# Delta rule recurrence: order of the query products, state products, state updates and output copies

### Which function is being tuned?

```python
def step(state, xs):
    qd, kd, u_c, w_c, qk_c, gl = xs
    v_new = u_c - w_c @ state
    o = qd @ state + qk_c @ v_new
    state = state * jnp.exp(gl)[..., None, None] + jnp.einsum('bhck,bhcv->bhkv', kd, v_new)
    return state, o
```

### What does the change do?

On TensorE the loop over the four heads that issued state, query and output products head by head becomes three loops: all query products with the old state, then all state products, then all output products. On VectorE the state update in blocks after the first no longer waits for the head's output product (`o_mm`), only for its own state product. The output copies of a block move behind the subtractions of the next block, ahead of its state updates; the loop gets one more pass for the copies of the last block.

```diff
@@ -2313,18 +2313,20 @@
                                     pe.wait_ge(r_d, at3(rd, t - 1, r))
                                 pe.matmul(ps[r][:, P:2 * P], blk(lt(m), t), blk(rest_, r) if t else blk(G[:, 16 + m, :], t),
                                           start=True, stop=True).then_inc(v_mm, 1)
+                            for r in range(NR if t else 0):
+                                m = NR * rd + r
+                                pe.wait_ge(o_tok, at(rd, t - 1, r))
+                                pe.wait_ge(qd_p, m + 1)
+                                pe.matmul(ps[4 + r][:, 0:P], blk(G[:, m, :], t), blk(state, r), start=True, stop=False)
+                            for r in range(NR if t < TB - 1 else 0):
+                                pe.wait_ge(vn_d, at(rd, t, r))
+                                if t == 0:
+                                    pe.wait_ge(*((back_a, 2 * H8 + 2 * rd + r + 1) if r < 2 else (tok_d, H8 + 2 * rd + r - 1)))
+                                pe.matmul(ps[r][:, 2 * P:3 * P], kdec(r, t), blk(vnew, r), start=True, stop=True).then_inc(s_mm, 1)
                             for r in range(NR):
                                 m = NR * rd + r
                                 pe.wait_ge(vn_d, at(rd, t, r))
                                 if t == 0:
-                                    pe.wait_ge(*((back_a, 2 * H8 + 2 * rd + r + 1) if r < 2 else (tok_d, H8 + 2 * rd + r - 1)))
-                                if t < TB - 1:
-                                    pe.matmul(ps[r][:, 2 * P:3 * P], kdec(r, t), blk(vnew, r), start=True, stop=True).then_inc(s_mm, 1)
-                                if t:
-                                    pe.wait_ge(o_tok, at(rd, t - 1, r))
-                                    pe.wait_ge(qd_p, m + 1)
-                                    pe.matmul(ps[4 + r][:, 0:P], blk(G[:, m, :], t), blk(state, r), start=True, stop=False)
-                                else:
                                     pe.wait_ge(qkt_m, m + 1)
                                 pe.matmul(ps[4 + r][:, 0:P], blk(qkt(m), t), blk(vnew, r), start=t == 0, stop=True).then_inc(o_mm, 1)
 
@@ -2393,27 +2395,26 @@
                             for t in range(TB - 1):
                                 ins = nc.vector.tensor_scalar(kdec(r, t), blk(ps[4 + r], t), tab[:, EKD, t, m:m + 1], None, ALU.mult)
                             ins.then_inc(tok_d, 1)
-                        for t in range(TB):
-                            for r in range(NR if t else 0):
+                        for t in range(TB + 1):
+                            for r in range(NR if 0 < t < TB else 0):
                                 m = NR * rd + r
                                 dve.wait_ge(ks_mm, at3(rd, t - 1, r))
                                 nc.vector.scalar_tensor_tensor(out=blk(rest_, r), in0=ps[r][:, 0:P], scalar=tab[:, BEGC, t, m:m + 1],
                                                                in1=blk(G[:, 16 + m, :], t), op0=ALU.mult, op1=ALU.subtract).then_inc(r_d, 1)
+                            for r in range(NR if t else 0):
+                                m = NR * rd + r
+                                dve.wait_ge(o_mm, at(rd, t - 1, r))
+                                nc.vector.tensor_copy(blk(G[:, m, :], t - 1), ps[4 + r][:, 0:P]).then_inc(o_tok, 1)
                             for r in range(NR if t < TB - 1 else 0):
                                 m = NR * rd + r
                                 dve.wait_ge(s_mm, at3(rd, t, r))
                                 if t:
-                                    dve.wait_ge(o_mm, at(rd, t, r))
                                     nc.vector.scalar_tensor_tensor(out=blk(state, r), in0=blk(state, r), scalar=tab[:, EGL, t, m:m + 1],
                                                                    in1=ps[r][:, 2 * P:3 * P], op0=ALU.mult, op1=ALU.add).then_inc(s_d, 1)
                                 else:
                                     if rd:
                                         dve.wait_ge(o_mm, at(rd - 1, TB - 1, r))
                                     nc.vector.tensor_copy(blk(state, r), ps[r][:, 2 * P:3 * P]).then_inc(s_d, 1)
-                            for r in range(NR):
-                                m = NR * rd + r
-                                dve.wait_ge(o_mm, at(rd, t, r))
-                                nc.vector.tensor_copy(blk(G[:, m, :], t), ps[4 + r][:, 0:P]).then_inc(o_tok, 1)
 
                 @block.scalar
                 def _(act):
```

### What did one profiled run look like?

How to read it: one execution, slowest core, us unless ns; L and a number is a source line. 1 busy time by engine, 2 the same in 40 slices (tenths; PEclk the granted TensorE clock), 3 DMA queues, 4 the chain that set the end, 5 groups by cost and what they waited for, 6 DMA issues and landing times. The chain is left out here.

```text
span 2367.6 us, 29447 instructions
## 1 busy us (share of the span) xinstructions
PE 2215.1 (94%) x10830; PEld 1782.3 (75%) x10830; DVE 1132.6 (48%) x1813; ACT 827.9 (35%) x1375; POOL 388.4 (16%) x421
## 2 busy tenths in 40 slices
PE   7999999999899999998899999999999975899988
PEld 6888887666577888886788778876888865776657
DVE  5444324333346444324665444347477375655433
ACT  4322223443334222223422232145344532433453
POOL 2111003013423111001300010002100040014441
PEclk8999999999989999999999999999999985989999
DMA  5333333511023333332243336420433200243202
GB/s 139 109 97 97 89 98 77 102 45 46 18 72 95 101 92 94 96 94 65 76 115 91 87 70 112 88 51 12 122 98 99 63 1 1 72 92 64 50 17 70
DMA packets 359318, 182.07 MB, mean 77 GB/s; under 512 B 41925, under 2 KB 356014, under 8 KB 358830
## 3 DMA queue, kind: packets, MB, share of 16 engines
q1 hardware_dynamic: 359214, 180.69, 29.3%
HBM read 176.14 MB, written 4.52 MB: 76 GB/s over the span
## 5 line engine op out<-in xcount | busy, mean ns | idle before, releaser
L311 PE MATMUL ps<-xh,wh 128*128 128x512 f32 x1920 | 763.6, 398 | 7.1 <-DVE wl L278 4.2
L313 PE MATMUL ps<-xh,wl 128*128 128x512 f32 x1920 | 749.4, 390 | 0.0
L312 PE MATMUL ps<-xl,wh 128*128 128x512 f32 x1920 | 749.1, 390 | 0.0
L278 DVE TENSOR_TENSOR wl<-raw,wh 128x1024 fp32r<-128x1024 f32 x334 | 423.0, 1267 | 437.1 <-ACT wh L268 432.4
L268 ACT ACTIVATE wh<-raw 128x1024 fp32r<-128x1024 f32 x334 | 342.1, 1027 | 393.3 <-PE ps L313 349.1
L311 PEld LDWEIGHTS ps<-xh,wh 128*128 128x128 f32 x1920 | 361.3, 188 | 99.9 <-issue 18.2
L313 PEld LDWEIGHTS ps<-xh,wl 128*128 128x128 f32 x1920 | 361.3, 188 | 76.6
L312 PEld LDWEIGHTS ps<-xl,wh 128*128 128x128 f32 x1920 | 361.7, 188 | 74.4 <-issue 2.4
L456 PE MATMUL ps<-xh,wh 128*128 128x512 f32 x304 | 131.1, 431 | 26.0 <-ACT xh L391 15.9
L449 POOL TENSOR_TENSOR acc<-acc,sq 128x512 f32<-128x512 f32 x72 | 102.5, 1424 | 275.2 <-ACT sq L830 178.0
L311 PE MATMUL ps<-a_hi,wh 128*128 128x512 f32 x352 | 136.9, 389 | 0.0
(11 more groups left out here) (381 smaller groups left out, 2455.7 us busy)
## 6 DMA issues: line engine op xcount, KB each, us to landing
raw<-in_w_ffn_gate SPq DMA_DIRECT2D x44, 512.0 KB, 3.8
raw<-in_w_ffn_up SPq DMA_DIRECT2D x44, 512.0 KB, 3.8
raw<-in_w_ffn_down SPq DMA_DIRECT2D x32, 512.0 KB, 3.7
raw<-in_conv_w_in SPq DMA_DIRECT2D x32, 512.0 KB, 4.1
raw<-in_fox_w_in SPq DMA_DIRECT2D x32, 512.0 KB, 9.6
raw<-in_gdn_w_in SPq DMA_DIRECT2D x32, 512.0 KB, 4.2
raw<-in_w_in SPq DMA_DIRECT2D x24, 512.0 KB, 3.8
raw<-in_swa_w_in SPq DMA_DIRECT2D x32, 256.0 KB, 3.7
```

Of the source, the lines that this page charges most:

```text
L278: nc.vector.tensor_tensor(wl[s][:, 0:kb, :], raw[r][:, 0:kb, :], wh[s][:, 0:kb, :].bitcast(F32), ALU.subtract).then_inc(lo_done, 1)
L311: pe.matmul(o, wh[s][:, kb, :], x_hi, start=start, stop=False)
L312: pe.matmul(o, wh[s][:, kb, :], x_lo, start=False, stop=False)
L313: return pe.matmul(o, wl[s][:, kb, :], x_hi, start=False, stop=stop)
```

### What were the times without the change?

| what | value |
|---|---|
| median of 3 runs | 2368.11 us (2366.32 to 2368.26) |
| the profiled execution | 2369.3 us, its span 2367.6 us |
| mean granted TensorE clock | 0.958 |
| TensorE busy (PE) | 2215.1 us, 94% of the span |
| VectorE busy (DVE) | 1132.6 us, 48% |
| ScalarE busy (ACT) | 827.9 us, 35% |
| both rounds of the recurrence | about 2002.9 to 2042.9 us of the span |

### What was predicted before the run?

The loop between TensorE and VectorE was taken to bound the recurrence. Savings of 2.6 us a round, 5.2 us in two, less about 0.2 us at the end, took 5.0 us off 2368.1: 2363.1 us, range 2361.4 to 2365.6.

### Did it help?

The edit hardly moved the run time (-0.28%).

The changed kernel takes 2360.5 us (median of 10 runs, 2358.25 to 2364.62) against 2367.47 us before (10 runs, 2364.74 to 2371.21): 0.9972 of the time before, 95% interval 0.9963 to 0.9981. That is 7.0 us less, clear of the noise, and a gain 2 us larger than forecast. The profiled executions stand at 2360.39 us (span 2358.7) and 2369.3 us (span 2367.6).

A forecast was written before the change was run, and what follows sets the result against it.

The forecast's parts named there:

- The loop between TensorE and VectorE sets the pace, and four output copies stand in it.: Third block: four output copies (0.88 us) precede VectorE's subtractions; TensorE idles 0.56 us, then follows their pace.
- A full block takes 4.51 us.: Recurrence blocks after the first: 4.51 us each, saving 0.64 us in the second, 0.99 in the third, about that in the fourth.
- The second round loses 0.2 us at its end, where the squares trail the last copies: End of the second round: ScalarE's squares trail the last output copies, taking about 0.2 us off the gain.
- What the recurrence gains is the whole difference: 5.0 us off 2368.1 us.: Whole kernel: 2.6 us saved a round, 5.2 us in two, less about 0.2 us, gives 2363.1 us.
- The range.: Whole kernel time: 2361.4 to 2365.6 us around the forecast of 2363.1 us.
- The way to slower: Six blocks expose 0.88 us of copies before query products and updates: lose 10.6, gain 5.0, near 2373.7 us; slower chance 0.03.

### Why was the prediction wrong?

The main cause of the gain is the one that was predicted: four output copies stood in VectorE's queue ahead of the subtractions, behind updates that waited for the output products, and with the change the recurrence takes 39.6 us where it took 44.2 us. The time came out at 2360.5 us where 2363.1 us were forecast, below the range of 2361.4 to 2365.6 us. The step that failed is the rest of the program, which the forecast counted at nothing: the total fell by 2.4 us more than the recurrence. Of the 2.6 us between forecast and result this makes 2.4, and 0.6 come from the kernel before itself (2367.5 us over 10 runs, 2368.1 over the 3 that were known); the recurrence gave 0.4 us less than forecast, which works the other way.

- *The loop between TensorE and VectorE sets the pace, and four output copies stand in it.* Right, and the main cause of the measured outcome: before, VectorE updated the last state only when the last output product had landed, then made four copies (0.88 us), and only then subtracted, 1.33 us after the old-state product. With the copies moved behind the subtractions and nothing else changed, the recurrence fell from 44.2 to 39.9 us; with the copies left in place, TensorE's new order and the updates no longer waiting for the output products, it fell to 39.8 us; with the new order alone it stayed at 43.9 us. What costs is the pair, updates that wait for the output products and copies queued behind the updates; breaking either is nearly enough (4.3 and 4.4 of 4.6 us), and the whole change gives 39.6 us. The Trainium skill, in "TensorE: Matmul & The Clock Gate", section "Architectural detail: the array is 16× 32×32, not 1× 128×128", says that VectorE takes its queue strictly in order. The trace agrees: before, the four copies started only at 2012.74, behind the last update at 2012.48, though the first head's output product had started at 2009.98.
- *A full block takes 4.51 us.* Mis-sized: 4.61 us measured. The forecast took 20 products at 0.223 us (4.46 us) and 0.05 us of waits. The trace of the changed kernel has 0.89 us from one group of four products to the next, but 1.04 us from the value products to the query products, as the value products follow the pace of the subtractions; so the waits are 0.15 us. The three later blocks gave 0.54, 0.89 and 0.89 us, not 0.64, 0.99 and 0.99.
- *The second round loses 0.2 us at its end, where the squares trail the last copies.* Mis-sized a little: from the last block's start to the table load the time fell from 5.90 to 5.12 us, 0.78 us against 0.89 us in the first round's fourth block, a loss of 0.1 us. With this the sum over the blocks is 4.5 us; the whole recurrence fell by 4.6 us, where 5.0 us were forecast.
- *What the recurrence gains is the whole difference: 5.0 us off 2368.1 us.* This is the step that failed. It put the work ahead of the recurrence and behind it at nothing, without a reason; the total fell by 7.0 us, 2.4 us more than the recurrence. By the recurrence alone the time would have been 2363.5 us (2368.1 less 4.6), inside the range. In the first profile of either kernel the unchanged work ahead was 4.0 us shorter and the work behind 0.3 us, which with the 4.6 us makes the 8.9 us between those spans. But 3.2 of the 4.0 us are a loss of that one execution of the kernel before: near 1380 us ScalarE waited 3.95 us for weights, and TensorE then stood idle 3.77 us instead of 1.70 us; seven other profiles, of this kernel, the changed one and parts of the change, do not have it. In its second profile the kernel before lost 4.0 us against its first at another place, and it came out 1.7 us slower than itself by the medians; two kernels with a gain of 4.3 and 4.4 us in the recurrence came out 5.8 and 3.7 us faster. That the 2.4 us are an effect of the edit is not shown, and no run tied them to one. Why the changed kernel kept them when it was run again (6.9 us faster) stays open.
- *The range.* Three runs were known, and they lay within 2 us. In 30 later runs the kernel before spread from 2364.04 to 2372.15 us, and offsets of 2 us between the medians of kernels come on top; a range of 1.7 us below the forecast left no room for them.
- *The way to slower*, copies exposed both ahead of the query products and ahead of the updates, did not come about. The copies started 1.47 us into the block (forecast: 1.46 us), and TensorE shows no wait ahead of the query products. Its price of 10.6 us was also too high: the fourth block of a round has no update, so copies can be exposed twice in four blocks and once in two, which makes 8.8 us.

### What carries over to other kernels?

When an engine with an in-order queue works in a loop with another, look at what stands in its queue ahead of the one instruction that the other engine waits for, and move work that nobody waits for behind it; here that was four copies, and moving that one loop gave 4.3 of 4.6 us. A wait costs by what is queued behind it: in TensorE's new order, with the output products in one group at the end of the block, the updates' wait for the output products cost 4.2 us with the copies behind it (43.9 against 39.8 us) and 1.2 us without them (40.8 against 39.6 us). For a change of 0.2%, measure the stage itself in the trace, since it repeats to 0.04 us where whole runs spread over 8 us.

### What did the runs show of the hardware that was not expected?

The same instructions took different times from profile to profile, by up to 5.8 us over the first 2000 us, while the recurrence repeated to 0.04 us between two profiles of one kernel. Two sources can be seen. One is a transfer: a wait of ScalarE of 3.95 us for weights, in one profile of eight, in a stretch that took 3.2 us longer there than in the seven others. The other is the granted clock, and it fell also where TensorE had no idle time: in three profiles it was busy without a gap and granted a mean of 1.00 from 1840 to 1848 us, and from 1848 to 1856 us, still without a gap, a mean of 0.79, with 0.50 (1.2 GHz) from 1851 to 1852 us. That cost 1.6 us in each of the three, and the five other profiles have 1.00 there. Two executions of the kernel before differ in the same way: over 35 us one was granted 1.00, with 136 matmul records, and the other 0.90, with 122. The Trainium skill, in "TensorE: Matmul & The Clock Gate", section "What's actually happening", says that the count of matmuls that one kernel issues at the lower of the two clock levels as it starts varies from run to run. These rows show the same of later spells at the lower level, 1.2 GHz, which come back all through this program.
